# The opening's loads regrouped, and conditioning slices in a slot of their own, in a transformer layer kernel

## The chip, the cores and the metric

The kernel runs on all 8 cores of one Trainium2 chip. Each core computes one of the 8 sequences of the batch with the same program and the same weights, and the cores exchange nothing. The metric is the device time in microseconds (us) of the slowest core. Each core has a matrix engine (TensorE, PE in the rows), a vector engine (VectorE, DVE), a scalar engine for functions such as exp (ScalarE, ACT), a general engine (GpSimd, POOL) and a queueing engine (SyncE, SP). Engines run their own instruction lists strictly in order and wait for each other on semaphores. Data comes from the chip's memory by 16 DMA engines, which serve a queue filled by POOL ("software_dynamic" in the profile) and one filled by SP ("hardware_dynamic").

## The reference

One decoder layer on x of 2048 tokens by 1024 channels per core, cut to what matters here:

```python
mod = (silu(c) @ w_ada + b_ada)          # 9 vectors of 1024 channels: 3 x (shift, scale, gate)
# FFN 1 (half step)
h = rmsnorm(x) * (1 + sc0) + sh0
x = x + 0.5 * g0 * ((silu(h @ w_gate) * (h @ w_up)) @ w_down)     # inner width 2816
# mixers, from one projection of h = rmsnorm(x) * (1 + sc1) + sh1
q, k, v, u, gv, gates = split(h @ w_in)
y_a = diff_attention(q, k, v) @ w_a_proj          # 8 heads, causal
y_b = (gelu(u) * spatial(layernorm(gelu(gv)))) @ w_b_proj
x = x + g1 * ((sigmoid(gates)[0] * y_a + sigmoid(gates)[1] * y_b) @ w_o)
# FFN 2: as FFN 1, with sh2, sc2, g2 and its own weights
```

## The kernel before, in words

x lies transposed in on-chip memory (channels on partitions, 8 chunks of 128), and tokens are worked in four blocks T = 0 to 3 of 512. Weights are read as float32 and cast to bfloat16 on the way by POOL's DMAs, into three slots of 6144 columns. `slice_plan` (L338) is the order of all weight slices, `slot_plan` (L359) says which slot each takes, and `w_ensure` (L531) queues the load of the next slices as soon as the code has seen the slot's last reader; at run time the load waits for that reader.

FFN 1 has 11 slices g of 256 inner columns. For each (g, T) there are 32 matmuls for gate and up (`emit_gu`, L767), then 16 for down (`emit_down`, L791), whose results DVE adds to x one chunk at a time (L803). The 18 conditioning slices ("ada", 512 columns of `w_ada` each, 32 matmuls one column wide, `ada_slice`, L625) are the source of `mod`. Slices 0 to 5 (sh0, sc0, g0) are loaded into memory of their own at the start; slices 6 to 17 go through the three slots in turn with the FFN slices, one after each FFN slice at T = 3 (`ada_iter`, L866), and the last two after the last FFN slice.

A norm of one block (`make_norm`, L671) is: 8 squares (L707 in the first phase, L692 and L693 later) on ACT or DVE, 8 matmuls with a matrix of ones, Ln and Exp on ACT (L714, L718), then per chunk a product on DVE (L729) and scale and shift on ACT or DVE (L736, L738). The first norm of block T sits just ahead of FFN slice 0 of block T.

After FFN 1 follow attention and the gate projections. The `att` slices hold q, k, v weights of one head, the `gate` slices those of the merge gates. 8 gate units (8 matmuls each; copy to a buffer by ACT L1057, stored by SP to `zgate`) come first in the code with head 0's projection, the others are spread over the heads. The scratch memory of attention overlaps x, so its first POOL operation (L980) waits for x to be saved (`xspill`) and for the last norm's products. Then come the slices u and gv of the gMLP branch, the branch projections (`ab`), `wo`, and FFN 2.

What sets the order on the engines: the code makes tasks with dependencies, and `Builder.order` (L217) plays them through with cost estimates and writes each engine's list in the order of that play: the ready task of lowest number goes first. Some tasks may go to either of two engines ("flex"). So a change of slots or dependencies can reorder instructions on every engine. In the list a DMA without dependencies is issued as soon as its engine comes to it.

## Time and profile before

| | us |
|---|---|
| time, median of 3 runs | 1965.01 (1964.53 to 1968.05) |
| time of the profiled execution | 1963.58 |
| its span on the slowest core (the trace shown) | 1962.0 |
| spans of the 8 cores | 1954.7 to 1962.0 |
| PE busy | 1798.8 (92%) |
| DVE busy | 1125.6 (57%) |
| ACT busy | 746.8 (38%) |
| POOL busy | 347.6 (18%) |

The profiled execution's own time is 1.6 us above its span, which lies before the first and behind the last instruction of the trace, and 1.4 us below the median. The two dies run alike (medians 1958.7 and 1958.5 us, granted clock 0.981 on both). Busy time says how long an engine worked, not what it waited for; that is read from the rows of the section below: what ended each idle stretch, and when.

### The profile page before, as it was taken

Reading aid. Unit: us, or ns where it says so; the run is one execution under the profiler, and the core shown is the slowest. Engines: PE = TensorE matmul, PEld = TensorE weight load, DVE = VectorE, ACT = ScalarE, POOL = GpSimd, SP = SyncE. Lnnn points to the kernel's source line nnn. Section 1 sums busy time; section 2 is a strip of 40 time slices with the busy share of each in tenths; the row PEclk is TensorE's granted clock in tenths of the full one; section 3 lists DMA queues with packets and bytes.
Section 4 is the critical chain, followed back from the end, with each engine's and each line's share of the span. In section 5 each row is a group of like instructions: output and inputs, shape, how many; then the busy total and the mean of one; then the engine's idle time right before and its main releaser. Section 6 shows DMA issues by size and latency. Waiting matters only on the chain.

```text
span 1962.0 us, 35705 instructions; the slowest of 8 cores (1954.7 to 1962.0 us)
## 1 busy us (share of the span) xinstructions
PE 1798.8 (92%) x12410; PEld 962.0 (49%) x12580; DVE 1125.6 (57%) x2045; ACT 746.8 (38%) x1218; POOL 347.6 (18%) x430
## 2 busy tenths in 40 slices
PE   0679999999978999999999989989997999999998
PEld 0334444444435766766766644444443444444443
DVE  0566666666685465455445421696646766666666
ACT  0541111111164666666666669842218111111110
POOL 0000000000004544355445320471000000000000
PEclk9799999999989999999999999999998999999999
DMA  9815332223364102102103225138861111221104
GB/s 185 193 28 84 70 71 54 54 54 74 74 172 106 28 25 61 50 34 66 50 34 66 50 67 129 23 76 152 214 160 33 33 33 33 40 58 33 33 1 172
DMA packets 47966, 145.79 MB, mean 74 GB/s; under 512 B 5640, under 2 KB 6832, under 8 KB 40880
## 3 DMA queue, kind: packets, MB, share of 16 engines
q0 software_dynamic: 8928, 74.45, 21.0%
q1 hardware_dynamic: 38864, 69.05, 11.9%
q8 instruction: 105, 1.72, 0.4%
q14 instruction: 69, 0.57, 0.1%
HBM read 184.37 MB, written 33.56 MB: 111 GB/s over the span
## 4 chain that ended last, share of the span: by engine, by line
PE 83%; DMA 6%; issue 4%; DVE 3%; ACT 3%; POOL 1%; DVEq 0%; SPq 0%; ACTq 0%; POOLq 0%
PE psum L567 72%; PE psum L1138 6%; PE psum L1087 4%; DMA arena<-wblob 3%; DMA arena<-xT 2%; PE psum L1002 1%; ACT arena L1100 1%; ACT arena L736 1%; DVE arena L729 1%; PE psum L1185 0%; DVE arena L1378 0%; DVE arena L803 0%; DVE arena L1113 0%; POOL arena L1382 0%; ACT arena L692 0%
## 5 line engine op out<-in xcount | busy, mean ns | idle before, releaser
L567 PE MATMUL psum<-arena 128*128 128x512 bf16 (+4 forms) x8698 | 1546.4, 334 | 137.3 <-DVE arena L708 34.6
L567 PEld LDWEIGHTS psum<-arena 128*128 128x128 bf16 (+1 forms) x8868 | 772.8, 98 | 888.9 <-issue 193.0
L803 DVE SCALAR_TENSOR_TENSOR arena<-psum,arena 128x512 f32<-128x512 f32 x704 | 481.1, 743 | 29.0 <-PE psum L567 28.5
L779 ACT ACTIVATE arena<-psum 128x512 f32<-128x512 f32 x176 | 104.9, 597 | 753.2 <-PE psum L567 392.5
L1100 ACT ACTIVATE arena<-psum 128x1024 bf16<-128x1024 f32 (+1 forms) x288 | 273.1, 974 | 68.1 <-PE psum L1087 43.3
L782 DVE TENSOR_TENSOR arena<-arena,psum 128x512 bf16<-128x512 f32 x176 | 120.9, 688 | 308.4 <-PE psum L567 300.0
L192 POOL DMA_DIRECT2D arena<-wblob x62 | 33.9, 547 | 1118.7 <-PE psum L567 1021.6
L1138 PE MATMUL psum<-arena 128*128 128x129 bf16 x2176 | 172.8, 222 | 4.9 <-DVE arena L1157 2.5
L1138 PEld LDWEIGHTS psum<-arena 128*128 128x128 bf16 x2176 | 134.8, 99 | 40.2 <-issue 33.1
L1087 PE MATMUL psum<-arena 64*128 64x256 bf16 (+1 forms) x1152 | 106.8, 269 | 15.0 <-ACT arena L1100 9.3
L1113 DVE TENSOR_TENSOR arena<-arena 128x256 bf16<-128x256 bf16 (+1 forms) x184 | 75.1, 431 | 35.2 <-ACT arena L1100 13.1
L980 POOL TENSOR_TENSOR arena<-arena 128x512 f32<-128x512 f32 x64 | 66.7, 1043 | 95.9 <-ACT arena L976 50.8
L988 POOL TENSOR_TENSOR arena<-arena 128x512 bf16<-128x512 f32 x64 | 67.4, 1053 | 66.0 <-ACT arena L986 39.1
L729 DVE TENSOR_TENSOR arena<-arena 128x512 f32<-128x512 f32 x96 | 60.5, 684 | 12.0 <-ACT arena L718 10.4
L1451 ACT ACTIVATE arena<-arena 128x512 f32<-128x512 f32 x64 | 39.9, 629 | 70.7 <-DMA arena<-zgate 70.2
L982 DVE TENSOR_REDUCE arena<-arena 128x8 f32<-128x512 f32 x64 | 43.5, 679 | 38.0 <-POOL arena L980 37.3
L1452 DVE TENSOR_TENSOR arena<-arena,psum 128x512 f32<-128x512 f32 x64 | 43.6, 684 | 33.9 <-PE psum L567 32.6
L1165 POOL TENSOR_TENSOR arena<-arena 128x256 f32<-128x256 f32 x64 | 46.8, 731 | 84.2 <-DVE arena L1157 84.1
L736 ACT ACTIVATE arena<-arena 128x512 bf16<-128x512 f32 x80 | 59.0, 802 | 6.2 <-DVE arena L652 3.2
L1057 ACT ACTIVATE arena<-psum 128x512 f32<-128x512 f32 x62 | 37.0, 597 | 61.7 <-PE psum L567 52.1
L1087 PEld LDWEIGHTS psum<-arena 64*128 64x128 bf16 x1152 | 35.3, 94 | 51.3 <-issue 28.2
L692 ACT ACTIVATE arena<-arena 128x512 bf16<-128x512 f32 x55 | 33.6, 626 | 67.5 <-DVE arena L1495 38.5
(81 smaller groups left out, 788.5 us busy)
## 6 DMA issues: line engine op xcount, KB each, us to landing
arena<-wblob POOLq DMA_DIRECT2D x22, 1536.0 KB, 11.6
arena<-wblob POOLq DMA_DIRECT2D x32, 1024.0 KB, 10.0
zgate<-arena SPq DMA_DIRECT2D x64, 256.0 KB, 2.4
arena<-zgate SPq DMA_DIRECT2D x64, 256.0 KB, 10.4
arena<-xT SPq DMA_DIRECT2D x4, 2048.0 KB, 22.0
xspill<-arena SPq DMA_DIRECT2D x32, 256.0 KB, 4.6
arena<-xspill SPq DMA_DIRECT2D x8, 1024.0 KB, 18.2
outT<-arena SPq DMA_DIRECT2D x32, 256.0 KB, 2.2
```

The source lines that it names most:

```text
L567: e.matmul(out_ap, l, r, start=s0, stop=s1),
L729: td = B.op("dve", lambda e, tap=tap, rap=rap, c=c, tsl=tsl: e.tensor_tensor(tap[:], xT[:, c, tsl], rap[:], ALU.mult), deps=deps + [tr] + ...
L736: ("act", lambda e, tap=tap, c=c, tsl=tsl: e.activation(hT[:, c, tsl], tap[:], AF.Identity, bias=sh[:, c:c + 1], scale=sc1p[:, c:c + 1])),
L779: ta = B.op("act", lambda e, sap=sap, gb=gb: e.activation(sap[:], psum[:, gb, :], AF.Silu), deps=sdeps + [tg])
L782: td = B.op("dve", lambda e, hap=hap, j=j, sap=sap, ub=ub: e.tensor_tensor(hap[:, j, :], sap[:], psum[:, ub, :], ALU.mult), deps=hdeps + [ ...
L803: tx = B.op("dve", lambda e, d=d, db=db, tsl=tsl: e.scalar_tensor_tensor(xT[:, d, tsl], psum[:, db, :], hg[:, d:d + 1], xT[:, d, tsl], ALU ...
L980: ts = B.op("pool", lambda e, qf=qf, sq=sq: e.tensor_tensor(sq[:], qf[:], qf[:], ALU.mult), deps=[tf] + sdeps)
L988: tn = B.op("pool", lambda e, qf=qf, qn=qn, qs=qs: e.tensor_tensor(qn.rearrange("p (g d) -> p g d", d=64), qf.rearrange("p (g d) -> p g d" ...
L1087: ts = B.op("pe", lambda e, m=m, j=j, jj=jj, qs=qs, w=w, sbk=sbk, q0=q0: e.matmul(psum[:, sbk + m, jj * 256:jj * 256 + w], kT[64 * m:64 * ...
L1100: te = B.op("act", lambda e, Ev=Ev, sbk=sbk, width=width: e.activation(Ev[:, :, 0:width], psum[:, sbk:sbk + 2, 0:width], AF.Exp, scale=0.1 ...
L1113: tls.append(B.op("dve", lambda e, Ev=Ev, c0=c0, wd=wd, ebb=ebb: e.tensor_tensor(Ev[:, :, c0:c0 + wd], Ev[:, :, c0:c0 + wd], ebb, ALU.mult ...
L1138: tok = B.op("pe", lambda e, sub=sub, m=m, Ev=Ev, c0=c0, j=j, first=first, final=final: e.matmul(psum[:, OB + sub, m * 129:m * 129 + 129], ...
```

## The change

The first block of x is loaded as two halves (chunks 0 to 3 and 4 to 7), as are all later blocks, each half with its own semaphore. Conditioning slice 0 waits for the first half; slices 2, 1, 3 and 4 wait for nothing in the code. FFN slice 0 comes as three transfers (gate, up, down) with a semaphore each, of which only the down part waits (for the first half of block 1). Block 1 waits for conditioning slice 3, block 2 for slice 4, conditioning slice 5 for the first half of block 2, block 3 for slice 5, and FFN slice 1 for the first half of block 3. sc0 and 0.5 g0 are derived in halves, and each chunk of the first norm waits for its own half only. FFN 1 slices now alternate between slots 0 and 1, and conditioning slices 6 to 17 all use slot 2, at T = 1 and T = 3 of each FFN slice (from g = 0, T = 3 on). att slices use slots 2 and 0 in turn, gate slices slot 1.

```diff
@@ slice_plan
-    order = [("ffn1", 0), ("ffn1", 1), ("ada", 6)]
-    nxt = 7
+    order = [("ffn1", 0), ("ffn1", 1), ("ada", 6), ("ada", 7)]
+    nxt = 8
     for g in range(2, NFG):
         order.append(("ffn1", g))
-        if nxt < 18:
-            order.append(("ada", nxt))
-            nxt += 1
-    while nxt < 18:
-        order.append(("ada", nxt))
-        nxt += 1
+        for k in range(2):
+            if nxt < 18:
+                order.append(("ada", nxt))
+                nxt += 1
@@ slot_plan
+        if key[0] == "ffn1":
+            slots[key] = key[1] % 2
+        elif key[0] == "ada":
+            slots[key] = 2
...
+        elif key[0] == "att":
+            slots[key] = (2, 0, 2, 0, 2, 0, 2, 0)[key[1]]
+        elif key[0] == "gate":
+            slots[key] = 1
@@ w_ensure
+                if j == 0:
+                    W["load"][j] = [B.dma("pool", slots[k][:, q * 2048:(q + 1) * 2048], wb_d[:, offs[j] + q * 2048:offs[j] + (q + 1) * 2048],
+                                          s_w0[q], lead.get(("part", q), [])) for q in range(3)]
@@ build_program, the opening
-        for T in range(NT):
-            if T == 1:
-                ada_early(0)
-                ada_early(1)
-                ada_early(2, [ada_load[0]])
-                ada_early(3, [ada_load[1]])
-                lead[0] = [ada_load[2]]
-                w_ensure(0)
-                ada_early(4, [W["load"][0]])
-            if T == 2:
-                ada_early(5, [x_tok[1]])
-            xd_ = [ada_load[2 + T]] if T else []
-            if T == 3:
-                lead[1] = [x_tok[2]]
-                w_ensure(1)
-                lead[2] = [W["load"][1]]
-            x_tok.append(B.dma("sp", xT[:, :, T * TB:(T + 1) * TB], xT_v[:, :, T * TB:(T + 1) * TB], xsem[T], xd_))
+        def x_in(T, deps=()):
+            x_tok.append([B.dma("sp", xT[:, 4 * k:4 * k + 4, T * TB:(T + 1) * TB], xT_v[:, 4 * k:4 * k + 4, T * TB:(T + 1) * TB],
+                                xsem[2 * T + k], deps) for k in range(2)])
+
+        x_in(0)
+        ada_early(0, [x_tok[0][0]])
+        for i in (2, 1, 3):
+            ada_early(i)
+        x_in(1, [ada_load[3]])
+        lead[("part", 2)] = [x_tok[1][0]]
+        w_ensure(0)
+        ada_early(4)
+        x_in(2, [ada_load[4]])
+        ada_early(5, [x_tok[2][0]])
+        x_in(3, [ada_load[5]])
+        lead[1] = [x_tok[3][0]]
+        w_ensure(1)
+        lead[2] = [W["load"][1]]
@@ ffn_phase
                 if T == NT - 1:
                     w_release((name, g), w_rd[g])
-                    if ada_iter is not None:
-                        ada_iter(g)
+                if ada_iter is not None and T % 2 == 1 and (g, T) != (0, 1):
+                    ada_iter(g)
@@ norm0
+            x8 = [x_tok[T][c // 4] for c in range(8)]
+            info = nb0(T, x8, [], [], phase="stats")
             if T == 0:
-                for i in range(4):
-                    ada_slice(i)
-                mod_finish0(0, None)
+                for k in range(2):
+                    ta_ = ada_slice(k)
+                    tb_ = ada_slice(k + 2)
+                    mod_finish0(k, (ta_, tb_))
@@ ada_iter
-            if g == NFG - 1:
-                while ada_next[0] < 18:
-                    ada_iter(-1)
```

The planned order shows three places. Line numbers of the changed kernel are 11 to 15 higher in this part than those of the kernel before (L567 is L578). The first place is POOL's list at the start of the program. 128x4096 is a conditioning slice, 128x6144 an FFN slice, 128x2048 a third of one; ada0_8 to ada0_13 are the semaphores of conditioning slices 0 to 5, and wslot_5 to wslot_7 those of slots 0 to 2. xload_16 and xload_17 are those of blocks 1 and 2. Before:

```order
L192 DMA arena<-wblob 128x4096 x2
L192 DMA arena<-wblob 128x4096 [waits ada0_8]
L192 DMA arena<-wblob 128x4096 [waits ada0_9]
L192 DMA arena<-wblob 128x6144 [waits ada0_10]
L192 DMA arena<-wblob 128x4096 [waits wslot_5]
L192 DMA arena<-wblob 128x4096 [waits xload_16]
L192 DMA arena<-wblob 128x6144 [waits xload_17]
```

And changed, where xload_18, 20, 22 and 24 are the first halves of blocks 0 to 3:

```order
L192 DMA arena<-wblob 128x4096 x3
L192 DMA arena<-wblob 128x2048 x2
L192 DMA arena<-wblob 128x4096
L192 DMA arena<-wblob 128x4096 [waits xload_18]
L192 DMA arena<-wblob 128x2048 [waits xload_20]
L192 DMA arena<-wblob 128x4096 [waits xload_22]
L192 DMA arena<-wblob 128x6144 [waits xload_24]
```

Six transfers (conditioning slices 2, 1, 3, the gate and up parts of FFN slice 0, conditioning slice 4) now stand without any wait ahead of conditioning slice 0, where two stood before.

The second place is PE's list where FFN 1 ends and attention begins. 128x1 x32 is a conditioning slice; 128x512 are FFN, norm and gate unit matmuls; 128x256 are q and k projections, 128x128 of L567 v projections, L1002 (L1017 changed) the transposes behind POOL's work on q and k. Before, from the last but two conditioning slices:

```order
L567 MATMUL psum<-arena 128x512 x134
L567 MATMUL psum<-arena 128x1 x32
L567 MATMUL psum<-arena 128x512 x11
L567 MATMUL psum<-arena 128x256 x16
L567 MATMUL psum<-arena 128x512
L567 MATMUL psum<-arena 128x256 x16
L567 MATMUL psum<-arena 128x512
L567 MATMUL psum<-arena 128x256 x16
L567 MATMUL psum<-arena 128x1 x32
L567 MATMUL psum<-arena 128x512
L567 MATMUL psum<-arena 128x128 x32
L567 MATMUL psum<-arena 128x256 x16
```

The next row before is `128x512 x64`, the 8 gate units, and then the transposes. Changed, from the last conditioning slice, which is now in FFN slice 6:

```order
L578 MATMUL psum<-arena 128x1 x32
L578 MATMUL psum<-arena 128x512 x917
L578 MATMUL psum<-arena 128x256 x16
L578 MATMUL psum<-arena 128x512
L578 MATMUL psum<-arena 128x256 x16
L578 MATMUL psum<-arena 128x512
L578 MATMUL psum<-arena 128x128 x32
L578 MATMUL psum<-arena 128x512
L578 MATMUL psum<-arena 128x256 x32
L1017 MATMUL psum<-arena 128x128 x8
```

The 64 matmuls of the gate units moved from behind the first projections to ahead of them, into the 917, and no conditioning slice is left among the projections. The first transposes now follow right behind the fourth projection.

The third place is PE's list at the end of attention, where slot 0 (wslot_5) holds the first u slice. 128x129 are attention's last products (L1138, changed L1153). Before:

```order
L1138 MATMUL psum<-arena 128x129 x8
L1138 MATMUL psum<-arena 128x129 [waits prog_act_1,prog_dve_2]
L1138 MATMUL psum<-arena 128x129 x7
L1138 MATMUL psum<-arena 128x129 [waits prog_act_1,prog_dve_2]
L1138 MATMUL psum<-arena 128x129 x5
L567 MATMUL psum<-arena 128x512 [waits wslot_5]
L567 MATMUL psum<-arena 128x512 x7
```

And changed:

```order
L1153 MATMUL psum<-arena 128x129 x8
L578 MATMUL psum<-arena 128x512 [waits wslot_5,prog_act_1]
L578 MATMUL psum<-arena 128x512 x7
L1153 MATMUL psum<-arena 128x129 [waits prog_dve_2]
L1153 MATMUL psum<-arena 128x129 x7
L578 MATMUL psum<-arena 128x512 x8
L1153 MATMUL psum<-arena 128x129 [waits prog_act_1,prog_dve_2]
L1153 MATMUL psum<-arena 128x129 x5
```

Two groups of u matmuls moved ahead of and between the last products of attention. The slot of the first u slice is now freed by the last att slice (head 7), and before it was freed by the last gate slice.

## Rows read from the trace of the kernel before

**Rows 1.** The page, part 4: share of the span by line in the chain that ended last.
```profile
PE psum L567 72%; PE psum L1138 6%; PE psum L1087 4%; DMA arena<-wblob 3%; DMA arena<-xT 2%; PE psum L1002 1%; ACT arena L1100 1%; ACT arena L736 1%; DVE arena L729 1%; PE psum L1185 0%; DVE arena L1378 0%; DVE arena L803 0%; DVE arena L1113 0%; POOL arena L1382 0%; ACT arena L692 0%
```
**Rows 2.** Windows by stage: length, busy per engine, granted clock, DMA share, GB/s.
```profile
0.00:49.00 49.00, 2.00 (x34) 1.06 (x34) 2.77 (x15) 3.95 (x7) 3.51 (x10) 1.00 0.95 185
49.00:112.00 63.00, 38.90 (x285) 17.41 (x290) 37.48 (x66) 40.20 (x59) 1.59 (x3) 0.80 0.74 162
112.00:560.00 448.00, 441.35 (x2287) 204.17 (x2327) 281.63 (x432) 65.07 (x106) 10.55 (x20) 1.00 0.36 70
560.00:615.00 55.00, 38.48 (x269) 20.33 (x271) 37.18 (x67) 38.65 (x67) 9.00 (x11) 0.84 0.60 146
1165.00:1280.00 115.00, 107.52 (x532) 50.57 (x544) 47.75 (x88) 90.83 (x119) 26.53 (x23) 0.97 0.31 75
```
**Rows 3.** Timeline of 40 to 112 us, PE and ACT: start, us, what [idle before <-releaser].
```profile
48.30 1.15 ACT L707 ACTIVATE arena<-arena 128x512 bf16<-128x512 f32 x2 [32.69 <-DMA arena<-xT]
...
62.67 9.60 PE L567 MATMUL psum<-arena 128*128 128x512 bf16 x34 [7.50 <-ACT arena L736]
...
83.33 17.18 PE L567 MATMUL psum<-arena 128*128 128x512 bf16 x97 [5.01 <-DVE arena L641]
...
95.61 6.05 ACT L707 ACTIVATE arena<-arena 128x512 bf16<-128x512 f32 x10 [2.13 <-DVE arena L803]
...
102.98 0.60 ACT L714 ACTIVATE arena<-psum 128x512 f32<-128x512 f32 x1
...
111.75 0.59 PE L567 MATMUL psum<-arena 128*128 128x512 bf16 x1 [5.84 <-ACT arena L736]
```
**Rows 4.** DMA of 10 to 35 us: both queues together, then POOL's alone.
```profile
DMA packets 1026, 4.75 MB, mean 190 GB/s; under 512 B 67, under 2 KB 71, under 8 KB 586
...
q0 software_dynamic: 503, 3.69, 85.6%
```
**Rows 5.** DMA of 45 to 48 us: SP's queue alone.
```profile
q1 hardware_dynamic: 638, 0.99, 101.1%
```
**Rows 6.** Timeline of POOL, 0 to 95 us: its weight loads.
```profile
1.55 1.20 POOL L192 DMA_DIRECT2D arena<-wblob  x2 [0.86 <-POOLq L448]
...
46.09 0.53 POOL L192 DMA_DIRECT2D arena<-wblob  x1 [16.61 <-DMA arena<-wblob]
60.88 0.53 POOL L192 DMA_DIRECT2D arena<-wblob  x1 [14.26 <-DMA arena<-xT]
77.08 0.53 POOL L192 DMA_DIRECT2D arena<-wblob  x1 [15.67 <-DMA arena<-xT]
```
**Rows 7.** Timeline of SP, 30 to 110 us: the issue that waits for block 3.
```profile
95.13 0.35 SPq L192 DMA_DIRECT2D ebscr<-arena  x1
```
**Rows 8.** Waits of PE, 120 to 560 us: us in total, times, longest.
```profile
PE psum L567 <- DMA arena<-wblob: 3.2, 4, 1.0
```
**Rows 9.** Waits of PE, 560 to 616 us.
```profile
PE psum L567 <- DVE arena L803: 8.1, 3, 3.7
PE psum L567 <- DMA arena<-wblob: 6.5, 2, 3.8
```
**Rows 10.** Timeline of 586 to 616 us, PE.
```profile
598.68 15.66 PE L567 MATMUL psum<-arena 128*128 128x512 bf16 x62 [3.80 <-DMA arena<-wblob]
614.17 0.61 PE L1002 MATMUL psum<-arena 128*128 128x128 bf16 x8
```
**Rows 11.** Timeline of POOL, 575 to 608 us.
```profile
599.47 3.07 POOL L980 TENSOR_TENSOR arena<-arena 128x512 f32<-128x512 f32 x3 [7.29 <-DMA xspill<-arena]
602.83 1.04 POOL L988 TENSOR_TENSOR arena<-arena 128x512 bf16<-128x512 f32 x1 [0.30 <-ACT arena L986]
```
**Rows 12.** The page, part 6: DMA issues, KB each, median us to landing.
```profile
zgate<-arena SPq DMA_DIRECT2D x64, 256.0 KB, 2.4
```
**Rows 13.** DMA of 580 to 600 us: its issues.
```profile
xspill<-arena SPq DMA_DIRECT2D x1, 256.0 KB, 19.4
```
**Rows 14.** Timeline of 1150 to 1180 us, PE.
```profile
1155.86 1.67 PE L567 MATMUL psum<-arena 128*128 128x512 bf16 x7 [0.16 <-DVE arena L1152]
...
1171.60 3.19 PE L567 MATMUL psum<-arena 128*128 128x512 bf16 x7 [6.12 <-DMA arena<-wblob]
```

More of the change, by code:

```diff
@@ L524, in build_program @@
         s_a0 = [B.new_sem("ada0") for _ in range(6)]
+        s_w0 = [B.new_sem("w0") for _ in range(3)]
         ada_view, ada_load, lead = {}, {}, {}
@@ L539, in w_ensure @@
                 n = slice_size(plan[j][0])
-                W["load"][j] = B.dma("pool", slots[k][:, 0:n], wb_d[:, offs[j]:offs[j] + n],
-                                     wsem[k], deps)
+                if j == 0:
+                    W["load"][j] = [B.dma("pool", slots[k][:, q * 2048:(q + 1) * 2048], wb_d[:, offs[j] + q * 2048:offs[j] + (q + 1) * 2048],
+                                          s_w0[q], lead.get(("part", q), [])) for q in range(3)]
+                else:
+                    W["load"][j] = B.dma("pool", slots[k][:, 0:n], wb_d[:, offs[j]:offs[j] + n],
+                                         wsem[k], deps)
                 W["next"] += 1
@@ L646, in ada_slice @@
             return t
[L648 removed]
+        hg_dep = [[], []]
         def mod_finish0(part, tok):
[L651 to L656 removed]
+            if part < 2:
+                t2 = B.op("dve", lambda e, part=part: e.tensor_scalar(der[:, 4 * part:4 * part + 4], modT[:, 8 + 4 * part:12 + 4 * part], 1.0, None, ALU.add), deps=[tok[1]])
+                mod_tok.setdefault(0, [None] * 8)
+                for c in range(4):
+                    mod_tok[0][4 * part + c] = [t2, tok[0]]
+            else:
+                part -= 2
+                t2 = B.op("dve", lambda e, part=part: e.tensor_scalar(der[:, 8 + 4 * part:12 + 4 * part], modT[:, 16 + 4 * part:20 + 4 * part], 0.5, None, ALU.mult), deps=[tok])
+                hg_dep[part].append(t2)
             return t2
@@ L708, in block @@
                             ("dve", lambda e, ap=ap, c=c, tsl=tsl: e.tensor_tensor(ap[:], xT[:, c, tsl], xT[:, c, tsl], ALU.mult))],
[L709 removed]
+                                  deps=deps + (xdeps if len(xdeps) < 8 else [xdeps[c]]))
                         sq.wrote(i, ta)
@@ L739, in apply_ @@
                             hT[:, c, tsl], tap[:], sc1p[:, c:c + 1], sh[:, c:c + 1], ALU.mult, ALU.add))],
-                        deps=[td] + hwar + moddeps))
+                        deps=[td] + hwar + (moddeps[c] if moddeps and isinstance(moddeps[0], list) else moddeps)))
                     tmp.read(j, th[-1])
@@ L759, in get_w @@
                               slot[:, 2048:4096].rearrange("p (k n) -> p k n", k=8),
-                              slot[:, 4096:6144].rearrange("p (j n) -> p j n", j=2), lt)
+                              slot[:, 4096:6144].rearrange("p (j n) -> p j n", j=2), lt if isinstance(lt, list) else [lt] * 3)
                 return wts[g]
@@ L797, in emit_down @@
                     _, db, _ = dbanks.next()
-                    tdn = mm_group(psum[:, db, :], [(wd[:, j, d * 128:(d + 1) * 128], hap[:, j, :]) for j in range(2)], hw, db)
+                    tdn = mm_group(psum[:, db, :], [(wd[:, j, d * 128:(d + 1) * 128], hap[:, j, :]) for j in range(2)], hw + [lt[2]], db)
                     hid.read(hi, tdn)
```

28 lines of the change are left out of this document (10 added, 18 removed).

## The prediction

> **What bounds the kernel now.** I read the chain of waits first. PE's matmuls of L567 are 72% of it, weight loads 3%, the load of x 2% [rows 1], so a gain can come only from PE's gaps and from stretches of low clock. The windows by stage say where these lie [rows 2]: 49 us at the start with 2.00 us of PE, the first norms and FFN starts (38.90 busy in 63 us, clock 0.80), the turn to attention (38.48 in 55 us, clock 0.84) and the end of attention (107.52 in 115). Between 120 and 560 us PE is busy nearly throughout, and its waits for weights come to 3.2 us in 4 pieces [rows 8]. These are the places that the change touches. The rest of the kernel keeps its work, so I price four terms, each from the waits that end last there.
>
> **The opening.** Three steps: when x's first block is there, when the first FFN slice can start, and when block 3 has its norm.
>
> Block 0 is late because both queues share the DMA engines. From 10 to 35 us 4.75 MB pass, 0.190 MB/us. POOL's queue takes 3.69 of it (0.148 MB/us), which leaves SP's 1.06 (0.042 MB/us), with packet counts nearly equal, 503 against 523 [rows 4]. Only when POOL's queue is empty does SP's run at 0.99 MB in 3 us, 0.33 MB/us [rows 5], and block 0 lands at 48.3 [rows 3]. Changed, the first half is not alone: six loads stand without a wait on POOL, 4 of 128x4096 and 2 of 128x2048, in bfloat16 4 x 1.05 + 2 x 0.52 = 5.24 MB. At 0.148 MB/us they keep the queue busy for 35 us. So x's first half (1.05 MB), at 0.042 MB/us from about 10 us, takes 25 us and lands at 35. Only then is conditioning slice 0 issued, behind what is left. In all, POOL's queue has 5.24 + 1.05 = 6.29 MB ahead of the first FFN slice, and had 4.19 + 1.57 = 5.77 before; the 0.52 more are 3.5 us during which SP's queue stays slow, less what the second half gets meanwhile. I estimate slice 0 at 48 to 50 us and the second half at 50 to 51, after 48.3 for the whole block.
>
> From landing to the first FFN matmul took 62.67 - 48.30 = 14.4 us [rows 3]. It began with eight squares, shared by ACT and DVE. Four now lie ahead of the landing, four squares of 1.15 / 2 = 0.58 us each on one engine or 2.2 us with their matmuls on two. So 50.8 + 14.4 - 2.2 = 63.0: the start moves by +0.3.
>
> The gain is later. Block 3 landed at 95.13 (SP's next issue waited for it) [rows 7], its squares began at 95.61 and its Ln ran at 102.98 [rows 3]. In the old order conditioning slice 4 was issued only at 46.09, slice 5 at 60.88 behind block 1, FFN slice 1 at 77.08 behind block 2 [rows 6], and block 3 shared the engines with that last load. Changed, slice 4 has landed before block 1, FFN slice 1 waits for the first half of block 3, and that block waits for slice 5 alone, still issued near 61. With the 14 to 17 us that POOL waited for each transfer before [rows 6], it lands near 76, and 2.1 MB at 0.33 to 0.19 MB/us take 6 to 11 us: block 3 is there at 82 to 87. Its squares then no longer wait for x but for ACT's turn. ACT stood idle for 2.13 us ahead of them, and the ten took 6.05 in one run on ACT. I take 2.7 us for the Ln, the 2.13 and one square's 0.6. The opening: -2.7 + 0.3 = -2.4, round -2.5. Bounds: -8 (all of the 7.50 us of idle PE ahead of the first FFN matmul [rows 3] goes), and +6 (slice 0, needed on PE behind the squares at about 52, lands 17 us after an x half that itself is late, which pushes everything behind it; 16.61 us was POOL's wait for FFN slice 0 [rows 6]).
>
> A rule speaks here. The Trainium skill ("DMA: Bandwidth & Descriptors", section "Queues, rings and completion order") says that each DMA engine goes round-robin between the queues that have work, a packet at a time. The trace agrees, with 503 and 523 packets; the bytes are unequal as POOL's packets were larger (7.3 against 2.0 KB). By it, whether x's half is early depends on whether anything at all is queued on POOL: with the others held back it would come at 0.33 MB/us, by 14 us. With packets of equal size it would be the rival D below.
>
> **FFN 1.** The four waits of 3.2 us for weights [rows 8] come from slots passed around between FFN and conditioning slices. Changed, FFN slices have two slots and conditioning its own, used every second block of tokens, half an FFN slice (441 / 10.5 / 2, about 21 us of PE) apart, and the DMA is 0.36 busy there [rows 2]. A load of either kind has far more than the time that it took at the start (15 us with all engines busy). -3.2, bounds -3.7 and 0: an FFN slice's slot is freed only when the one before the next begins, so a whole slice of about 42 us covers its load. The two conditioning slices per FFN slice add nothing, as their number stays; two of them (x32, 0.94 us each) only leave the turn to attention.
>
> **The turn to attention.** Before, PE waited 6.5 us for weights (two waits, longest 3.8) and 8.1 us for DVE's adds L803 [rows 9]. Conditioning slices 16 and 17 and gate slice 0 came late there. Both weight waits go, and the gate units, 64 matmuls, stand ahead of attention's projections and fill PE while DVE ends its adds. But then the transposes follow straight behind the projections, and they need POOL. POOL's chain begins with L980 at 599.47, after 7.29 us idle that ended with the save of x: 3.07 us, then L988 from 602.83 for 1.04 [rows 11]. So transposes cannot come before 603.9 unless the save is earlier, while before they came at 614.17 behind 15.66 us of PE work that covered POOL [rows 10]. The end of the turn lies between 603.9 (-10.3) and 614.2 (0). With the second head half through POOL too I take 608, -6. Clock: it was 0.84 in these 55 us [rows 2], a gap of PE remains, now ahead of the transposes, so I give nothing for it.
>
> **The end of attention.** At 1171.60 PE starts the first u matmuls after 6.12 us of waiting for the slot's load, and the first seven then take 3.19 us, where the same seven took 1.67 at 1155.86 [rows 14]: half clock after the pause, 1.5 us. The slot was freed by the last gate slice. Changed, that slot's last reader is head 7's projection, long done, so the u slice is there and its first groups even stand between attention's last products. gv slice 0 now waits for the last gate unit, but 16 u groups of 8 matmuls at 1.67 x 8 / 7 = 1.9 us (30 us in all) lie ahead of its use. -6.1 - 1.5 = -7.6; bounds -9 and -4.5, as ACT has more to do there (90.83 us busy in 115 [rows 2]) and u's Gelu among attention's Exp costs table loads.
>
> **The sum.** -2.5 - 3.2 - 6.0 - 7.6 = -19.3. The profiled execution took 1963.6, 1.4 below the median of the runs; 1944.3 there, 1945.7 against the median. With half the distance to the bounds in each term the forecast's own range is 1938 to 1953.
>
> **The rivals.**
> B. The opening loses. x's half lands at 40 and conditioning slice 0 takes 16.6 us from there, 56.6 for a need at 52: +5 in place of -2.5, 1953.2. For it: FFN slice 0 took that long with both queues busy [rows 6]. Against it: POOL's queue holds only 0.8 MB when slice 0 is issued.
> C. The turn gives nothing: POOL's chain, without the 15.66 us of gate work that covered it, is late for the next heads too. 1951.7; B and C together 1959.2. For it: PE had 16.5 us idle in these 55, of which only 6.5 are weights. Against: L980 waits for the save of x, which does not move back.
> D. x's packets and POOL's get equal bytes (0.095 MB/us each): x's half is there at 21, slice 0 with the rest, and the first FFN matmul at 57. The opening gives -8, the time is 1940.2. The trace speaks against it, since x's packets came at 2 KB [rows 4, 5].
> E. Slower than before. The gate units' results leave ACT over 3 buffers, and SP stores them. Such a store lands in 2.4 us when nothing else moves [rows 12], but the units now stand where x is saved and weights come, and there a store of the same size took 19.4 [rows 13]. Eight stores over 3 buffers are two more rounds: 2 x 18 = 36 us, less the 15 us that PE works on them (8 units of 1.9), +21 for -6: 1972.7. It eats the whole gain of the other terms (13.3) when a store takes over (13.3 + 15) / 2 = 14.2 us. Against it: the 19.4 fell together with eight saves and several weight loads, the latter being gone.
>
> **Chances.** Forecast 0.60; B 0.14; C 0.12; both 0.03; D 0.06; E 0.05. The range 1937 to 1958 leaves out E, B with C, and the far ends. A measurement of this kernel tells about 0.2%, 4 us, from no change: faster (under 1961) 0.91, within 0.05, slower 0.04.
>
> **What will show it.** Opening: the first half of x at 35 and conditioning slice 0 issued right behind, the first FFN matmul near 63, block 3 landed under 88, the Ln at 100. A first half before 25 speaks for D, a first FFN matmul at 68 for B. FFN 1: no wait of PE for weights between 120 and 560. The turn: gate units ahead of projections without waits for a store of `zgate` (else E), transposes 6 us earlier against the end of FFN 1, with a gap of PE ended by POOL. The end of attention: no 6 us wait, no seven matmuls at 3.19. The forecast is wrong if PE's sum of waits for weights stays, or if new waits on ACT or POOL take more than 10 us in the turn.

## The result, and the profile after

| | before | changed |
|---|---|---|
| median of 20 runs each, us | 1966.9 | 1962.4 |
| ratio to before, 95% interval | | 0.9976 [0.9966, 0.9986] |
| a second set of runs, on another chip | 1966.9 | 0.9983 [0.9968, 0.9998] |

The changed kernel is faster by 0.24%, 4 to 5 us. I had forecast 19.3 us and a range of 1937 to 1958, so the prediction was wrong in size: a quarter of the gain came, and the time lies outside the range.

The spans of the eight cores in the profiled execution, of which the page shows the slowest, core 2:

```profile
core 0: 1945.9 us, clock 0.984
core 1: 1949.7 us, clock 0.985
core 2: 1958.1 us, clock 0.981
core 3: 1950.1 us, clock 0.984
core 4: 1951.7 us, clock 0.984
core 5: 1946.7 us, clock 0.985
core 6: 1944.7 us, clock 0.987
core 7: 1955.5 us, clock 0.983
```

Before, they lay between 1954.7 and 1962.0. The mean of the eight fell from 1958.7 to 1950.3, by 8.4 us, but the slowest only by 3.9: the cores now lie 13.4 us apart, before 7.3. One execution is little to go by, so I take from each run of the second set the cores of the dies on which no lowered clock shows, and compare their mean with that of the kernel before on the same chip; in the text this is "the mean core". It is 1959.1 before and 1954.1 changed (5.0 us less), with a standard deviation over cores of 4.1 and 5.4 us. The metric is the slowest of eight such cores.

Windows of core 2 at the places of [rows 2] (which are of core 0), with the same columns:

```profile
0.00:49.00 49.00, 3.87 (x38) 1.56 (x38) 3.29 (x16) 4.39 (x7) 4.05 (x11) 1.00 0.95 173
49.00:112.00 63.00, 38.27 (x280) 17.21 (x284) 37.38 (x66) 38.44 (x56) 2.11 (x4) 0.91 0.71 172
112.00:560.00 448.00, 444.14 (x2355) 206.71 (x2396) 283.60 (x440) 65.03 (x106) 11.61 (x22) 0.99 0.41 75
560.00:615.00 55.00, 36.81 (x205) 20.59 (x207) 37.32 (x63) 35.79 (x61) 6.42 (x7) 0.82 0.42 108
1165.00:1280.00 115.00, 108.19 (x568) 51.57 (x577) 45.52 (x85) 92.04 (x121) 24.70 (x23) 0.99 0.34 77
```

The stretch to 49 us holds little PE still (3.87 us, before 2.00), and the turn to attention holds less (36.81 us against 38.48). The gain in the last row is small too (108.19 against 107.52).

**The opening.** POOL's weight loads, timeline of core 2 (start, us, what, idle before and what ended it), to set beside [rows 6]:

```profile
1.55 3.31 POOL L192 DMA_DIRECT2D arena<-wblob  x6 [0.85 <-POOLq L454]
34.26 0.53 POOL L192 DMA_DIRECT2D arena<-wblob  x1 [29.39 <-DMA arena<-xT]
56.10 0.53 POOL L192 DMA_DIRECT2D arena<-wblob  x1 [21.31 <-DMA arena<-xT]
64.82 0.53 POOL L192 DMA_DIRECT2D arena<-wblob  x1 [8.19 <-DMA arena<-xT]
81.17 0.53 POOL L192 DMA_DIRECT2D arena<-wblob  x1 [15.82 <-DMA arena<-xT]
```

Six loads go out at once, and conditioning slice 0 is issued at 34.26, when x's first half is there (forecast 35). In 10 to 35 us the two queues moved:

```profile
q0 software_dynamic: 630, 3.53, 83.6%
q1 hardware_dynamic: 631, 1.25, 17.6%
```

630 and 631 packets, and 2.8 times the bytes on POOL's queue; in [rows 4] it was 3.5 times, also with packet counts nearly equal. PE and ACT after that, where [rows 3] had the same steps:

```profile
52.13 1.15 ACT L723 ACTIVATE arena<-arena 128x512 bf16<-128x512 f32 x2 [17.18 <-DMA arena<-xT]
...
64.40 10.84 PE L578 MATMUL psum<-arena 128*128 128x512 bf16 x37 [6.09 <-DVE arena L724]
...
96.30 6.01 ACT L723 ACTIVATE arena<-arena 128x512 bf16<-128x512 f32 x10 [1.83 <-PE psum L578]
...
103.62 0.60 ACT L730 ACTIVATE arena<-psum 128x512 f32<-128x512 f32 x1
...
112.40 3.15 PE L578 MATMUL psum<-arena 128*128 128x512 bf16 x7 [5.85 <-ACT arena L752]
```

The second half is there at 52.13, and FFN work starts at 64.40, where before it was 62.67. The halves of block 3 have landed at 80.6 and 85.0 us (the issue at 81.17 waited for the first), but its squares still begin at 96.30 and the Ln runs at 103.62, where before it was 95.61 and 102.98. The squares wait for PE, not for x.

**FFN 1, and the turn.** Between 120 and 560 us PE no longer waits for weights [rows 8]; one wait of 0.9 us for DVE is left. From 560 to 616 us (who waits for whom: us in total, times, longest), as in [rows 9]:

```profile
PE psum L1017 <- POOL arena L1003: 7.9, 2, 7.5
PE psum L578 <- ACT arena L991: 4.1, 1, 4.1
PE psum L578 <- DVE arena L819: 3.4, 1, 3.4
```

The 6.5 us for weights are gone, and DVE's 8.1 are 3.4. In their place PE waits 7.9 us for POOL, ahead of the transposes, and 4.1 for ACT. Why ACT was late stands in the timeline of core 2:

```profile
594.03 0.60 ACT L1072 ACTIVATE arena<-psum 128x512 f32<-128x512 f32 x1 [7.59 <-DMA zgate<-arena]
594.52 0.59 ACT L730 ACTIVATE arena<-psum 128x512 f32<-128x512 f32 x1
...
609.11 3.10 POOL L995 TENSOR_TENSOR arena<-arena 128x512 f32<-128x512 f32 x3 [27.34 <-ACT arena L752]
...
613.47 0.58 PE L1017 MATMUL psum<-arena 128*128 128x128 bf16 x4 [7.51 <-POOL arena L1003]
```

The copy of the last gate unit needs a buffer whose store to `zgate` has not landed, ACT stands for 7.59 us, and the Ln of a norm is queued behind it. POOL starts 9.6 us later than in [rows 11], and what ends its idle time is no longer the save of x but ACT L752, the last norm's scale and shift; the last save had landed at 596.2. Stores of 256 KB took a median of 12.1 us to land between 580 and 600 us. Five of the eight cores have this wait, of 3.6 to 7.6 us; on the other three it is nil, and POOL starts near 600 there.

**The end of attention** in the timeline of core 2, where [rows 14] had 6.12 us of waiting:

```profile
1172.50 3.62 PE L578 MATMUL psum<-arena 128*128 128x512 bf16 x16
1175.45 1.28 ACT L1287 ACT_TABLE_LOAD   x1 [6.72 <-DMA zgate<-arena]
1177.48 7.71 PE L578 MATMUL psum<-arena 128*128 128x512 bf16 x34 [1.36 <-ACT arena L1287]
```

PE waits 1.36 us only. But the first Gelu waits 6.72 us for a last store of `zgate`, the four PSUM banks that PE's u groups write in turn are full, and PE stops for them.

### The profile page after: what moved, and what is told of

Its sections match the earlier page's. It is cut to its first block, busy times and chain, and to the rows that moved or that the text cites. A ratio compares the mean times of both kernels' runs of the same rounds, so it can differ in the third digit from the quotient of the medians.

```text
span 1958.1 us, 35719 instructions; the slowest of 8 cores (1944.7 to 1958.1 us)
## 1 busy us (share of the span) xinstructions
PE 1799.9 (92%) x12411; PEld 966.0 (49%) x12580; DVE 1126.5 (58%) x2050; ACT 741.8 (38%) x1212; POOL 351.9 (18%) x433
## 4 chain that ended last, share of the span: by engine, by line
PE 85%; issue 4%; DMA 4%; DVE 3%; ACT 3%; POOL 1%; SPq 0%; DVEq 0%; ACTq 0%; POOLq 0%
PE psum L578 73%; PE psum L1153 6%; PE psum L1102 4%; DMA arena<-xT 3%; ACT arena L1115 1%; DVE arena L745 1%; PE psum L1017 1%; DMA zgate<-arena 1%; ACT arena L752 1%; DMA arena<-wblob 1%; PE psum L1200 0%; DVE arena L1399 0%; POOL arena L1397 0%; DVE arena L1128 0%; POOL arena L1399 0%
## 5 line engine op out<-in xcount | busy, mean ns | idle before, releaser
L578 PE MATMUL psum<-arena 128*128 128x512 bf16 (+4 forms) x8699 | 1547.0, 334 | 124.9 <-DVE arena L620 19.0
L578 PEld LDWEIGHTS psum<-arena 128*128 128x128 bf16 (+1 forms) x8868 | 776.2, 99 | 873.4 <-issue 173.3
L1153 PE MATMUL psum<-arena 128*128 128x129 bf16 x2176 | 173.2, 223 | 4.1 <-DVE arena L1172 2.1
L1153 PEld LDWEIGHTS psum<-arena 128*128 128x128 bf16 x2176 | 135.2, 99 | 39.6 <-issue 31.9
L752 ACT ACTIVATE arena<-arena 128x512 bf16<-128x512 f32 x79 | 58.5, 802 | 7.4 <-DVE arena L745 3.6
L1023 DVE TENSOR_SCALAR arena<-psum,arena 128x256 bf16<-128x256 bf16 x64 | 22.3, 349 | 58.3 <-PE psum L1017 51.4
```

The costliest lines, as they stand in the source:

```text
L578: e.matmul(out_ap, l, r, start=s0, stop=s1),
L752: ("act", lambda e, tap=tap, c=c, tsl=tsl: e.activation(hT[:, c, tsl], tap[:], AF.Identity, bias=sh[:, c:c + 1], scale=sc1p[:, c:c + 1])),
L1153: tok = B.op("pe", lambda e, sub=sub, m=m, Ev=Ev, c0=c0, j=j, first=first, final=final: e.matmul(psum[:, OB + sub, m * 129:m * 129 + 129], ...
```

## The experiments

Because the cores differ, each run is read twice: by the ratio of the slowest core, which is the metric, and by the mean core defined above. All were compared with the kernel before on the same chip. The last column is the change of the mean core; with 36 to 88 cores and a deviation of 3.5 to 5.7 us, it is good to about 1 us.

| run | what | ratio [95%] | mean core, us |
|---|---|---|---|
| e0_changed | the changed kernel | 0.9983 [0.9968, 0.9998] | -5.0 |
| e1_opening | before + opening | 1.0003 [0.9994, 1.0013] | +0.9 |
| e2_slots | before + slots and order | 0.9986 [0.9975, 0.9997] | -5.1 |
| e3_uslot | before + u's slot alone | 0.9980 [0.9951, 1.0008] | -9.2 |
| e4_zbuf8 | changed + 8 gate buffers | 0.9976 [0.9966, 0.9987] | -5.8 |
| e5_split | changed + gate units split | 0.9982 [0.9971, 0.9993] | -3.0 |
| e7_ada4 | changed + slice 4 held back | 0.9922 [0.9909, 0.9936] | -14.1 |
| e8_zall | changed + free first Gelus | 0.9964 [0.9950, 0.9977] | -7.6 |
| e12_open2 | before + opening, slice 4 held back | 0.9968 [0.9956, 0.9980] | -6.7 |
| e10_open2_uslot | e12 + e3 + free Gelus | 0.9915 [0.9902, 0.9928] | -18.2 |
| e11_ada4_zall_zb4 | changed + three repairs | 0.9920 [0.9907, 0.9933] | -16.3 |
| e9_all | e11 + gate units split | 0.9940 [0.9925, 0.9954] | -13.5 |

Where the time goes is read from one profile each. The marks are starts of the same instruction in each core's timeline, mean of eight cores, as difference to the kernel before in us:

| mark (before, us) | changed | e0 | e1 | e2 | e3 | e7 | e10 |
|---|---|---|---|---|---|---|---|
| first Silu (66.6) | +2.2 | +2.3 | +2.4 | 0.0 | -0.1 | -7.3 | -8.0 |
| block 3's first Silu (123.4) | +0.6 | +0.7 | +0.2 | -0.2 | -0.3 | -7.0 | -8.1 |
| last Silu of FFN 1 (552.7) | +0.8 | +0.9 | +1.3 | -0.1 | +0.5 | -6.8 | -7.6 |
| first Exp (613.2) | +1.4 | -0.6 | +0.5 | +1.6 | +0.2 | -8.0 | -8.6 |
| last Exp (1159.6) | +2.3 | +3.0 | +0.5 | +3.1 | -0.6 | -5.6 | -7.4 |
| last Gelu of gv (1289.7) | -3.8 | -0.3 | +0.5 | -0.6 | -5.2 | -9.5 | -14.2 |
| first Silu of FFN 2 (1499.7) | -8.5 | -4.4 | +1.0 | -4.3 | -8.8 | -13.4 | -17.9 |

**The changed kernel again.**

> The changed kernel again, beside its parts and on the same chip. Theory 1 (the gain of the mean core is real, the slowest core loses part of it): mean over the cores about 8 us below before, slowest core only 4 to 5 us below, as the cores spread over 13 us in place of 7. Theory 2 (the spread of the one profile was chance): both fall by the same 8 us. Stage by stage, means over the 8 cores against before: first FFN matmul +2, third of the FFN 1 stages about 0, end of FFN 1 +1, first Exp +1.4, end of the gMLP slices -4, start of FFN 2 -8.

The mean core fell by 5.0 us and not by 8, so the 8.4 of the first profile were partly luck; the slowest core fell by 2.5 (1966.4 to 1963.9 in the mean of the runs). Theory 1 holds in kind: the mean of the slowest cores lies 8.3 us above the mean core of the same runs, before 5.7. With six runs the 8.3 is good to about 1 us; in the first set of runs, with fifteen, it is 7.2.

**The opening alone.** The edit is the change without its parts in `slice_plan`, `slot_plan` and `ada_iter`.

> Kernel before with the new opening alone (loads, halves of x, halves of the derived vectors, norm by halves); slots and slice order as before. My prediction priced the opening at -2.5 us. Theory 1 (block 3 was never waiting for x; the start of the first FFN matmul moves by +2 and is partly taken back): block 3's first gate matmul at +0.6 us, the whole kernel within +-1 us, ratio 1.000. Theory 2 (prediction): ratio 0.9987, 2.5 us less.

Ratio 1.0003, mean core +0.9: theory 1. Block 3 had landed at 82.4 us in the mean of the eight cores, before at 93.5, so 11 us earlier, and its first Silu is at +0.2. The term of -2.5 was wrong.

**The slots and the order of slices alone.** The complement: only those three parts.

> Kernel before with the new slots and slice order alone; opening as before. Prediction: -16.8 us, ratio 0.9914. Theory 1 (all of the gain is here, but it is -9 in the mean core, and the turn to attention gives nothing since gate units now wait for their stores and the transposes for POOL): mean core -9 us, slowest -5, ratio 0.9973; turn to attention (last Silu to first Exp) +0.5 us in the mean, with 4 to 8 us of ACT waiting for stores of zgate in about half of the cores. Theory 2 (the new opening costs what the slots give): ratio 0.991 or less here.

Mean core -5.1, ratio 0.9986: all of the gain is here, as theory 1 says, but it is 5 and not 9. The turn from last Silu to first Exp became 1.7 us longer. The slowest core waits as in the changed kernel (waits of 560 to 622 us):

```profile
PE psum L1005 <- POOL arena L991: 8.2, 2, 7.8
ACT arena L1060 <- DMA zgate<-arena: 7.3, 1, 7.3
...
PE psum L573 <- ACT arena L979: 3.6, 1, 3.6
```

Six of its eight cores have the wait for `zgate`, of 6.4 to 7.9 us.

**The slot of the first u slice alone.**

```diff
-            slots[key] = {("u", 0): 0, ("gv", 0): 1, ("gv", 1): 2, ("u", 1): 0}[key]
+            slots[key] = {("u", 0): 1, ("gv", 0): 0, ("gv", 1): 2, ("u", 1): 1}[key]
```

and slots 0 and 1 exchanged for everything behind it.

> Kernel before with one thing changed: the first u slice takes the slot that head 7's projection frees, and the first gv slice the one that the last gate slice frees (slots 0 and 1 exchanged from there on). Loads of FFN 1, conditioning slices and opening as before. Prediction priced this at -7.6 us. Theory 1 (the end of attention holds the whole gain of the change): the 6.2 us wait goes, the gMLP slices end 6 us earlier and the merge behind them gains 3 to 4 us more; mean core 8 to 10 us faster than before, ratio about 0.996, as good as all slot changes together. Theory 2 (the Gelus then wait for the last stores of zgate, so PE is only let go a few us earlier): the wait turns into one of ACT for zgate and one of PE for ACT, mean core 3 to 5 us faster, ratio about 0.998.

The mean core gains 9.2 us, more than the whole change. The ratio of the slowest cores is uncertain, for two of eleven runs took 1978 and 1980 us, while their median is 1957.5; what made those two long stays open. The wait of 6.1 us in [rows 14] has become this, in the profile's slowest core:

```profile
1167.15 3.62 PE L567 MATMUL psum<-arena 128*128 128x512 bf16 x16
1172.27 10.52 PE L567 MATMUL psum<-arena 128*128 128x512 bf16 x48 [1.51 <-ACT arena L1272]
```

Theory 1 holds. By the table, 4.6 us come until gv's last Gelu and 3.6 between that and FFN 2. In the second stretch, the merge of the branches, PE of core 0 waited 12.0 us before for L1452, L1357 and L1338 between 1280 and 1410 us, and the slowest core here 7.8. I read this as gv work that is done earlier and no longer overlaps the merge (two of the three lines are gv's); no run tests it. I had not priced it.

**More buffers for the gate units.** The order of every engine's list is unchanged; the stores get 8 semaphores in place of 4 as well.

```diff
-        zsb = Rot([palloc(F32, TB) for _ in range(3)])
+        zsb = Rot([palloc(F32, TB) for _ in range(3)] + [view(U_OFF + 2048 * (k + 1), F32, TB) for k in range(5)], ada_rd[4:6])
```

> Changed kernel with 8 buffers in place of 3 for the gate units' results (the 5 more lie over conditioning slices 4 and 5, dead by then); the order of all engines is the same row by row. Theory 1 (ACT's wait for a store, 0 to 7.6 us by core, makes the turn late and the cores unequal): no wait of ACT for zgate, the mean core 3 us and the slowest core 5 to 7 us faster than the changed kernel, ratio to before about 0.9945. Theory 2 (the spread comes from the clock, and the wait is hidden behind POOL): the waits go but the ratio stays at 0.9976, spread of cores as in the changed kernel.

No core waits for `zgate` in the turn any more, and the first Exp comes at -1.8 us against before. The mean core gains only 0.8 us on the changed kernel. A part is lost again in the heads: from first to last Exp this run takes 3.5 us longer than before, and PE waits 3.3 us for weights there in the mean of the eight cores, where it was 1.1 before. The two profiles of the changed kernel fit to that, with +0.9 us at 0.4 us of such waits and +3.6 at 2.8. I had put waits for weights in the heads at nothing.

The slowest core lies 5.9 us above the mean core, as before the change, in place of 8.3, and gains 3.0 us. So the wait seems to cost the metric by making cores unequal. The other runs with the changed kernel's slots and no such wait on any core of their profile say the same: 5.0 us in e5, 6.1 each in e9 and e11. It is not the only cause of spread, since e3 lies at 10.0 us with the gate units where they were. Of what theory 1 asked, about half came for the slowest core and a quarter for the mean one; the ratio alone (0.9976 against 0.9983 and 0.9976) could not tell.

**The gate units split.** 4 of 8 in place of all ahead of the projections, the others behind the third.

```diff
-        for k in range(8):
+        for k in range(4):
             gate_unit(*gates.pop(0))
...
+        for fn in first[:4]:
+            fn()
...
+        for k in range(4):
+            gate_unit(*gates.pop(0))
...
-        for fn in first:
+        for fn in first[4:]:
             fn()
```

> Changed kernel with 4 of the 8 first gate units put behind the third projection in place of ahead of all. Theory 1 (PE's 8 us wait for POOL ahead of the transposes is what ate the gain of the turn, since the gate units that used to cover it now stand ahead): the wait falls from 8.2 us to under 5, the turn (last Silu to first Exp) is 3 us shorter, and the mean core 3 us faster. Theory 2 (the turn is bound by the norm of block 3 on ACT and DVE, whose products POOL waits for; PE's order doesn't matter): transposes at the same distance from the last Silu, ratio as the changed kernel, 0.998.

PE's wait for POOL rose:

```profile
PE psum L1017 <- POOL arena L1003: 10.3, 2, 9.9
```

It is 10.3 to 10.4 us on all eight cores, where the changed kernel had 7.9 to 8.4. What PE does first doesn't matter, since the transposes wait for block 3's norm and POOL behind it: theory 2. The mean core lost 2 us. By the marks of the one profile it lies behind the first Exp, which comes at -1.1 (-0.6 in the changed kernel's second profile), while FFN 2 starts at -3.0 (-4.4). A part is PE's wait for u's first Gelus, 3.1 us in the mean of the cores against 2.3; the rest stays open.

**Conditioning slice 4 held back.**

```diff
-        ada_early(4)
+        ada_early(4, [x_tok[0][1]])
```

> Changed kernel in which conditioning slice 4 waits for the second half of x's first block, so that 4.2 MB in place of 5.2 MB stand on POOL's queue ahead of conditioning slice 0. Theory 1 (x's first block is complete when POOL's queue is empty, 7 us per 1.05 MB): slice 0 lands 7 us earlier at 42, the second half at 43, the first FFN matmul at 62 in place of 69; of that 2 to 4 us are left at the end of the opening, as slice 4 comes later. Theory 2 (the opening is bound behind x by ACT and DVE, norm by norm): first FFN matmul earlier, but the third block's gate matmuls as in the changed kernel (124 us), ratio 0.998.

This is the largest effect of all: 9.1 us of the mean core and ratio 0.9922. POOL's loads now:

```profile
1.56 2.78 POOL L192 DMA_DIRECT2D arena<-wblob  x5 [0.86 <-POOLq L454]
32.87 0.53 POOL L192 DMA_DIRECT2D arena<-wblob  x1 [28.53 <-DMA arena<-xT]
41.02 0.53 POOL L192 DMA_DIRECT2D arena<-wblob  x1 [7.62 <-DMA arena<-xT]
```

x's block 0 is complete at 41 us (39 to 44 on the eight cores), in place of 52, and PE starts FFN work at 52.80 in place of 64.40, each on its profile's slowest core:

```profile
52.80 11.15 PE L578 MATMUL psum<-arena 128*128 128x512 bf16 x69 [6.44 <-ACT arena L752]
```

Theory 1 holds, and I had underrated its size: 9.6 us at the first Silu against the changed kernel's second profile, and 7.7 of them still there at block 3. Conditioning slice 0 now lands at 45 to 46 us, behind x's second half, and has become what a first matmul waits for on two cores (0.3 and 2.9 us). The list of PE changes a little as well (slice 4's 32 matmuls stand further behind), so the run doesn't part the load from that order; both come from the one wait. That block 0 lands 10 us earlier speaks for the load.

**The first Gelus without the wait for all stores.** All engines' lists are unchanged.

```diff
-AF.Gelu), deps=[tu] + z_all + t_eb)
+AF.Gelu), deps=[tu] + (z_all if c >= 4 else []) + t_eb)
```

> Changed kernel in which the Gelus of the first u slice no longer wait for all stores of zgate (its results lie where no gate buffer is); all engines' orders are the same row by row. Theory 1 (u groups that moved ahead fill 4 PSUM banks and then stand, as ACT waits up to 9 us for the last store): ACT's wait for zgate ahead of the first Gelu goes, PE's waits for the Gelus (1.4 to 4 us) go, no half clock in the stretch; the end of attention is 3 to 5 us shorter and the cores more alike (0 to 8 us of difference in this stretch now), ratio about 0.996. Theory 2 (ACT is full there anyway with table loads): the wait goes, the u groups end 1 us earlier, ratio 0.998.

PE's u matmuls run through:

```profile
1171.17 13.97 PE L578 MATMUL psum<-arena 128*128 128x512 bf16 x64
```

The waits for the Gelus (1.4 us in the mean of the cores in one profile of the changed kernel, 2.3 in the other) and ACT's for the store are gone on all cores, and the mean core gains 2.6 us. Theory 1, somewhat under its size (3 to 5 us); the cores still differ (deviation 4.5).

**The better opening on the kernel before.**

> Kernel before with the new opening alone, and conditioning slice 4 made to wait for the second half of x's first block; slots and slice order as before. Theory 1 (the opening was spoiled by one slice too many ahead of slice 0, and its gain stays to the end): mean core 7 to 8 us faster than before, ratio 0.996; the opening as it was changed gave +0.9 us. Theory 2 (the gain of that edit beside the new slots was partly chance or came from what follows): mean core 0 to 3 us faster.

-6.7 us and 0.9968: theory 1. One wait turns the new opening from +0.9 into -6.7.

**Opening, u slot and free Gelus on the kernel before.**

> The same opening, and the slot exchange for the first u and gv slices, and Gelus of the first u slice that don't wait for the stores of zgate; FFN 1 and conditioning slices go through the three slots as before. Theory 1 (the gains add, and the conditioning slices' own slot and the gate units ahead of the projections are worth nothing): mean core 8 + 9 + 1 = 18 us faster than before, ratio 0.991, better than the changed kernel with the same opening (14 us). Theory 2 (the conditioning slices' own slot is needed): waits for weights come back in FFN 1 and the turn, 11 to 13 us, ratio 0.994.

-18.2 us, 0.9915, the fastest of all: theory 1. Waits for weights stay in the turn (4.7 us on the profile's slowest core), yet there is none for POOL:

```profile
PE psum L572 <- DVE arena L813: 8.1, 3, 3.7
PE psum L572 <- DMA arena<-wblob: 4.7, 2, 2.5
```

**The changed kernel with three repairs, and with the gate units split besides.** e11 takes e7's and e8's edits and a fourth gate buffer, e9 adds e5's.

> Changed kernel with three repairs: conditioning slice 4 behind x's first block, Gelus of the first u slice without the wait for all stores of zgate, and 4 in place of 3 buffers for the gate units' results. Theory 1 (they add: -9, -3, -1): mean core 17 us faster than before, slowest core 15, ratio 0.991. Theory 2 (later stages give back what an earlier one gains): as with the opening alone, 14 us and ratio 0.992.

> The kernel with the three repairs, and 4 of the first 8 gate units behind the third projection. Theory 1 (PE's order in the turn matters): the wait of PE for POOL ahead of the transposes is under 5 us in place of 8.2, and the mean core 2 us faster than without it. Theory 2 (the turn is bound by the norm of block 3 and POOL behind it, and a pause less there only moves): within 1 us of the kernel with the three repairs, cores less spread.

e11 gives -16.3 (0.9920), near theory 1's sum. e9 gives -13.5 (0.9940), and PE's wait for POOL is 10.3 us again: the split is 2.8 us worse, after 2.0 in e5, and neither theory foresaw it. e10 and e11 share the opening, a u slot that attention frees early, and free Gelus; between -18.2 and -16.3 the conditioning slices' own slot and the gate units ahead are worth nothing, or up to 2 us less than nothing.

## Why the prediction was wrong, point by point

In short, five steps failed. The waits that the change removes were taken at the size of the slowest core. Block 3's norm was held to wait for x, and it waits for earlier work of PE and DVE. POOL's start in the turn was held to wait for the save of x, and it waits for a norm that the gate units had moved back. The stores of `zgate` were left to a rival of chance 0.05 and stood in the sum with nothing, and they stop ACT twice. And the heads were left out of the sum, where waits for weights take a part of the gain back.

**What the page of one core showed.** I read every term from core 0, the slowest of eight. The slowest core is a selection of bad luck, and waits of which it had most were counted in full. FFN 1: core 0 waited 3.2 us for weights; four of the eight cores waited 1.3 to 3.2 and four not at all, so it is 1.1 in the mean. In the turn it was 6.5 on core 0, and 4.1 in the mean of the eight. When core 0 is relieved, another is the slowest. This is 2.1 us of the term for FFN 1 and 2.4 of that for the turn.

**The opening (-2.5, measured +0.9).** The transfers came as worked out: first half at 34 (35), second at 52 (50.8), block 3 at 81 to 85 (82 to 87). Two steps failed. The first: I took "its squares then no longer wait for x" from a landing at 95.05 to 95.13 and a start at 95.61. But [rows 3] names DVE L803 as what ended ACT's idle time there, and at least x was not: with x 11 us earlier, the squares start as late. The second: "the start moves by +0.3" came out as +2.2 at the first Silu, since the halved squares saved half of what I said (from the block's landing to the first Silu it is 17.8 us on core 2, 52.13 to 69.96, and was 18.9), and the block landed up to 1.3 us later than forecast. What I had in hand and didn't use was the sum of bytes. I wrote that POOL's queue had 6.29 MB ahead of the first FFN slice, where 5.77 had been, and priced those 0.52 MB at 3.5 us; e7 shows that the 1.05 MB of slice 4, not needed before the adds, cost 9 us. Rival B had the sign right at this place, and the bytes ahead as the reason, but not the wait: it had x's half at 40 and slice 0 too late for PE. The first half came at 32 to 34, and slice 0 landed at 49 to 51, ahead of x's second half on every core (50 to 52), so PE never waited for it. What held the norm up was the second half of x. The rule of the Trainium skill ("DMA: Bandwidth & Descriptors", section "Queues, rings and completion order"), turns a packet at a time, agrees with 630 against 631 packets; rival D's equal bytes are refuted by 3.53 against 1.25 MB.

**FFN 1 (-3.2).** The waits went, on every core. In the mean they were 1.1, and two conditioning slices moved in, which I had left in the turn's account; at the 0.94 us each of the forecast they are 1.9. The stretch from block 3's first Silu to the last Silu came out at +0.2, so they took the gain back. (Such marks are good to about 1 us: e1, which changes nothing in this stretch, has +1.1 there.)

**The turn (-6.0, measured about 0).** The transposes came at 604.6 on core 0 of the changed kernel and at 613.5 on core 2; I had said 608. The mean start fell from 609.4 to 608.8 and 607.0 in the two profiles, and the first Exp moved by +1.4 and -0.6. The 4.1 us of weight waits went, and a wait of 8 us for POOL came, where gate units used to cover it. Rival C had the outcome. The step that failed is the one I held against C: "L980 waits for the save of x, which does not move back". Before, the save ended POOL's idle time on four of the eight cores and a product of the last norm on the other four. Changed, the last save landed at 591.4 to 596.2 in both profiles, and POOL started only at 600.3 to 609.1, released by the last norm (ACT L752) on all cores; in the mean it started at 604.4 and 602.7, before at 597.2. The gate units stand ahead of that norm on PE and ACT: its Ln ran at 589.0 in the mean before, at 593.3 in e4, where no store is waited for, and at 596.4 in the first profile of the changed kernel. So of POOL's 7.2 us, 4.0 come with the order alone, and 3 more with rival E's stores. E had the right place and mechanism. Its size was 3.9 us in the mean of eight cores, and 2.6 in the second profile, not 21, for the stores took 12.1 us and not 18, and one copy of eight waited. I had made E a question of slower or not. An eighth to a fifth of it was enough to spread the cores.

**The end of attention (-7.6).** The part until gv's last Gelu was -6.1 in the first profile, -3.3 in the second. The wait for weights went, and a smaller one for Gelus took its place (e8: 2.6 us). Behind that the merge gave 4.7 and 4.1 us that I had not counted. The e3 run shows that this place alone is worth 9 us. So this term was sound in its wait; it missed ACT's wait for the stores and the merge, and the two fall in opposite directions.

**What is left of the sum.** By the mean core: opening +0.9, slots -5.1, which make -4.2, against -5.0 measured for both. The slowest core lost 2.6 more to the wider spread by the second set of runs (1.5 by the first), of which e4 gave 2.4 back. The slot changes together (-5.1) give 4 us less than a better u slot alone (-9.2). The marks of e2 and e3 place it: 2.0 us between last Silu and first Exp (e3 -0.3, e2 +1.7), which is the turn as told above, and 2.3 between first and last Exp. There PE waits 1.1 us for weights in the mean of e2's cores and 0.3 in e3's; the rest, where the order within the heads differs, stays open. Which of the two edits of order does it was not tried.

My own range was also added up wrongly: half the distance to the bounds of each term gives 1940 to 1956, and not 1938 to 1953. The time of 1962.4 lies outside either.

## What to carry to other kernels

Read a term from all cores before it is summed: a wait that only the slowest core shows is worth its mean over the cores, and an edit that makes a wait depend on a transfer's luck can cost the slowest core more than the mean one. In an opening bound by transfers, add up the bytes that stand ahead of the first thing needed, and put nothing there that is needed later; one wait on the issue of 1 MB was worth 7.6 and 9.1 us. Believe the releaser that a row names over a landing that happens to lie near. When work is moved ahead of its old cover, look at the buffers of its results, at who is queued behind their copies, and at whom it used to cover.

## What the runs showed of the hardware

Over the runs and cores of one kernel, a core's time differed by some 20 us (1943.5 to 1965.7 in the first set of the changed kernel, and 1943.5 to 1964.4 on core 2 alone) with the same instructions. Time and clock go together: in that set, the core times with a mean granted clock of 0.985 or more are 1949.6 us in the mean, those with 0.982 or less 1958.1. Which of the two drives the other these numbers don't say. One place can be read closer. In the first profile of the changed kernel the stretch from attention's last product to u's last Gelu took 90.4 to 91.3 us on the six cores where PE kept its 2.4 GHz, and 93.7 and 94.3 us on the two that fell to 1.2 GHz for a part of it, having waited 1 to 2 us longer for a Gelu of gv just before (3.4 and 4.0 us, against 1.7 to 2.6). The 1.2 GHz lasted 3.4 us on core 2, which is 1.7 us of lost work, about what the pause itself cost. The length of the pause doesn't decide alone: in the second profile core 4 kept 2.4 GHz after 3.1 us, and core 1 lost it after 3.0.

A store of 256 KB to `zgate` landed in 2.4 us in the median of the kernel before, but in 12.1 us between 580 and 600 us of the changed kernel, where saves of x and a weight load were under way.
